# Two transformer blocks on one core: norms and residuals by token halves at every border, a reordered front, and overflow tables built later

## The edit

It has five parts.

1. **Borders.** The last down tile of a feed-forward runs by token halves (half 0 for both row groups `j`, then half 1) and signals `y_half` after half 0; the last tile of the mixer's output projection signals likewise. `post_norm_act` and `post_norm_dve` go half by half, each with its own square, root, reciprocal, gain and residual.
2. **Front norms.** The first norm's strips are split between ACT and DVE, and PE waits strip by strip. The residual after the output projection goes by halves on `y_half`, and the norm before the router uses the half-by-half functions of the layers.
3. **Attention.** Two score buffers, maxima and sums. PE does the second token tile before the GLA state matmuls, and the GLA output after `scores(0)`; the GLA norm moves into the rounds.
4. **Overflow tables.** The block count and `gT` come first; the tables follow after the first block's choice (`overflow_dve`), and SP alone waits for them.
5. **Store.** The output is written in two halves.

```diff
+            sp.wait_ge(sem("blocks"), 2)
             with sp.If(blocks > NE):
...
         def post_norm_act(act, half, p, done):
             for t in range(TT):
                 if t:
-                    act.wait_ge(sem("y_gained"), p + 1)
+                    done()
+                else:
+                    act.wait_ge(sem("y_half"), p + 2)
+                nc.scalar.activation(xn[:, t, :], y_ps[:, t, :], ACT.Square, accum_out=ss[:, t:t + 1])
+                act.drain()
+                nc.scalar.activation(ss[:, 2 + t:3 + t], ss[:, t:t + 1], ACT.Sqrt, bias=bias, scale=scale)...
...
         def post_norm_dve(dve, p):
-            nc.vector.tensor_tensor(y_gain[:, 1, :], y_ps[:, 1, :], post_gain[:], ALU.mult)...
-            nc.vector.tensor_tensor(y_gain[:, 0, :], y_ps[:, 0, :], post_gain[:], ALU.mult)
-            dve.wait_ge(sem("branch_rms"), 2 * p + 2)
-            nc.vector.reciprocal(ss[:, 2:4], ss[:, 2:4])
             for t in range(TT):
+                dve.wait_ge(sem("branch_rms"), 2 * p + t + 1)
+                nc.vector.reciprocal(ss[:, 2 + t:3 + t], ss[:, 2 + t:3 + t])
+                nc.vector.tensor_tensor(y_gain[:, t, :], y_ps[:, t, :], post_gain[:], ALU.mult)
+                dve.drain()
                 nc.vector.scalar_tensor_tensor(out=x[:, t, :], in0=y_gain[:, t, :], ...
...
+        def u_strip(pe, i, k):
+            pe.wait_ge(sem("u_bank57" if k & 2 else "u_bank46"), i * 4 + k // 4 * 2 + k % 2 + 1)
...
         def win1_pe(pe):
-            pe.wait_ge(sem("u_ready"), 1)
-            feature(pe, 0, 6)
+            feature(pe, 0, 2, lambda k: u_strip(pe, 0, k))
...
             token(pe, 0, 7)
+            pe.wait_ge(sem("qk_rms"), 2)
+            token(pe, 1, 0)
             pe.wait_ge(sem("v_tok"), 1)
...
+            token(pe, 2, 1)
+
+        def gla_out_pe(pe):
             pe.wait_ge(sem("gla_step"), 4)
...
             scores(0)
+            gla_out_pe(pe)
+            pe.wait_ge(sem("scores_read"), 1)
+            scores(1)
             for r in range(3):
+                if r == 1:
+                    pe.wait_ge(sem("heads_out_rms"), 1)
                 for n, ks in SLICES_OF[r]:
...
+                if r == 0:
+                    gla_mean_pe(pe)
+                    pe.wait_ge(sem("scores_read"), 2)
+                    scores(2)
...
         def attention_dve(dve):
+            read(0)
+            gla_out_dve(dve)
+            for r in range(3):
                 if r == 0:
-                    gla_norm_dve(dve)
+                    read(1)
                 dve.wait_ge(sem("exps"), r + 1)
...
+                if r == 0:
+                    read(2)
+                    gla_norm_dve(dve)
...
+        def wout1_dve(dve):
+            for t in range(TT):
+                if t:
+                    multiplied(dve, T_WOUT1 + 3, 0)
+                else:
+                    dve.wait_ge(sem("y_half"), 1)
+                nc.vector.tensor_tensor(xn[:, t, :], y_ps[:, t, :], gmod[:, 0, :], ALU.mult)
+                dve.drain()
+                nc.vector.tensor_tensor(x[:, t, :], x[:, t, :], xn[:, t, :], ALU.add)...
...
+            nc.vector.tensor_copy(itmp[:, P + 3:P + 4], more[:, 3, 0:1]).then_inc(sem("blocks"), 1)
+            dve.wait_ge(sem("router_mm"), 3)
+            nc.vector.tensor_copy(gT[0:NE, :], bank(2, TOK)[0:NE, :]).then_inc(sem("router_step"), 1)
+
+        def overflow_dve(dve):
...
             choose_bias(slice(0, 1))
+            overflow_dve(dve)
             with dve.Fori(0, blocks) as b:
...
+            if last:
                 for t in range(TT):
+                    for j in range(2):
+                        ins = half(j, t)
+                    if t == 0:
+                        ins.then_inc(sem("y_half"), 1)
...
+            sp.wait_ge(sem("x_half"), FINAL - 1)
+            sp.dma_start(rows[:, 0, :], x[:, 0, :]).then_inc(sem("stored"), 16)
             sp.wait_ge(sem("x_new"), FINAL)
-            sp.dma_start(out.rearrange("a (t p) d -> p (a t) d", p=P), x[:]).then_inc(sem("stored"), 16)
+            sp.dma_start(rows[:, 1, :], x[:, 1, :]).then_inc(sem("stored"), 16)
```

More of the change, by code:

```diff
@@ L524, in split_token_tile @@
                                     k == 0, k == KT - 1, False)
+                if last and t == 0:
+                    ins.then_inc(sem("y_half"), 1)
             ins.then_inc(sem("split_mm"), 1)
@@ L1067, in attention_dve, with read @@
         def attention_dve(dve):
-            for r in range(3):
+            def read(r):
+                S, mx = S_of[r % 2], mx_of[r % 2]
                 dve.wait_ge(sem("scores"), r + 1)
+                if r == 2:
+                    dve.wait_ge(sem("probs_turned"), 1)
                 mask = mask_qk[:].unsqueeze(1).to_broadcast([P, 4, P])
@@ L1239, in wout1_pe @@
             for n in range(1, 4):
-                token_tile(pe, T_WOUT1 + n, 0,
-                           [bank(2 * t + n // 2, 2, W)[:, n % 2, :] for t in range(TT)], yT)
+                landed(pe, T_WOUT1 + n, 0)
+                w = wcols(T_WOUT1 + n)
+                for t in range(TT):
+                    for k in range(KT):
+                        ins = nc.tensor.matmul(bank(2 * t + n // 2, 2, W)[:, n % 2, :], yT[:, k, t * P:(t + 1) * P],
+                                               w[:, k, :], start=(k == 0), stop=(k == KT - 1))
+                    if n == 3 and t == 0:
+                        ins.then_inc(sem("y_half"), 1)
+                ins.then_inc(w_used, 1)
         def moe_residual_dve(dve):
@@ L1740, in ffn_down_pe, with half @@
             wh, wl = (w[k3].rearrange("p (j n) -> p j n", n=D) for w in (WH, WL))
-            for j in range(2):
-                for t in range(TT):
-                    ts = slice(t * P, t * P + P)
-                    for h in range(2):
-                        hs = slice(512 * h, 512 * h + 512)
-                        ins = passes_mm(ps[:, 2 * t + h, :], wh[:, j, hs], wl[:, j, hs], HH[:, par, j, ts],
-                                        HL[:, par, j, ts], False, False, last and j == 1, True)
+            def half(j, t):
+                ts = slice(t * P, t * P + P)
+                for h in range(2):
+                    hs = slice(512 * h, 512 * h + 512)
+                    ins = passes_mm(ps[:, 2 * t + h, :], wh[:, j, hs], wl[:, j, hs], HH[:, par, j, ts],
+                                    HL[:, par, j, ts], False, False, last and j == 1, True)
+                return ins
+            if last:
+                for t in range(TT):
+                    for j in range(2):
+                        ins = half(j, t)
+                    if t == 0:
+                        ins.then_inc(sem("y_half"), 1)
+            else:
+                for j in range(2):
+                    for t in range(TT):
+                        ins = half(j, t)
             ins.then_inc(sem("tile_mm"), 1)
@@ L2750, in _ @@
             if upto >= 2:
[L2751 removed]
+                rms_pe(pe, 1)
                 router_pe(pe)
```

187 lines of the change are left out of this document (81 added, 106 removed).

## The program it belongs to

```python
# first block
u  = rms(x) * (1 + scale(c)) * g + shift(c)
x  = x + gate1(c) * (mixer(u) @ w_out)          # mixer: attention, block attention, GLA, RG-LRU
u2 = rms(x) * (1 + scale2(c)) * g2 + shift2(c)
x  = x + gate2(c) * moe(u2)                     # router, top 4 of 32 experts, SwiGLU
# second block, twice
h = h + 0.5 * rmsnorm(swiglu(rmsnorm(h, ffn1_pre), gate, up, down), ffn1_post)
h = h + rmsnorm(mixer2(rmsnorm(h, mix_pre)), mix_post)
h = h + 0.5 * rmsnorm(swiglu(rmsnorm(h, ffn2_pre), gate, up, down), ffn2_post)
```

## Baseline

| what | us |
|---|---|
| median of 3 runs (lowest, highest) | 3052.09 (3050.87, 3056.59) |
| the profiled execution, its own time | 3047.45 |
| its span, first to last instruction | 3045.8 |
| PE busy (matmul) | 2831.9, 93% of the span |
| weight loads of PE | 2072.7, 68% |
| DVE busy | 1221.8, 40% |
| ACT busy | 948.1, 31% |
| mean granted TensorE clock | 0.969 of 2.4 GHz |

### Its profile

How to read it: one execution, slowest core, us unless ns; L and a number is a source line. 1 busy time by engine, 2 the same in 40 slices (tenths; PEclk the granted TensorE clock), 3 DMA queues, 4 the chain that set the end, 5 groups by cost and what they waited for, 6 DMA issues and landing times. The chain is left out here.

```text
span 3045.8 us, 46060 instructions
## 1 busy us (share of the span) xinstructions
PE 2831.9 (93%) x18389; PEld 2072.7 (68%) x18389; DVE 1221.8 (40%) x1620; ACT 948.1 (31%) x1200; POOL 67.4 (2%) x130
## 2 busy tenths in 40 slices
PE   7877999999999999999899999899799899998898
PEld 4654444343434333399888988799799789888897
DVE  2544111111111111164574736544544764555544
ACT  2211111111111111153422555444443333462443
POOL 3001000000000000010000000100100000000000
PEclk9986999999999999999999999899899999999999
DMA  7483999999999999975333624455565345335452
GB/s 268 153 317 113 409 419 417 419 417 418 418 418 418 417 418 417 406 232 182 124 119 113 193 93 137 140 180 165 164 213 179 91 124 158 120 111 166 159 192 71
DMA packets 321671, 737.71 MB, mean 242 GB/s; under 512 B 14200, under 2 KB 234928, under 8 KB 283648
## 3 DMA queue, kind: packets, MB, share of 16 engines
q1 hardware_dynamic: 316768, 726.71, 64.9%
q0 software_dynamic: 4768, 9.12, 1.3%
HBM read 734.73 MB, written 1.05 MB: 242 GB/s over the span
## 5 line engine op out<-in xcount | busy, mean ns | idle before, releaser
L1438 PE MATMUL ps<-u_upper,w_lower 128*128 128x256 f32 x1984 | 524.5, 284 | 0.8 <-DVEq L2335 0.8
L480 PE MATMUL ps<-arena,ring 128*128 128x256 f32 x2304 | 513.3, 383 | 4.3 <-DVE arena L384 4.3
L480 PEld LDWEIGHTS ps<-arena,ring 128*128 128x128 f32 x2304 | 439.5, 192 | 65.6 <-DVE arena L384 4.4
L1438 PE MATMUL ps<-u_upper,w_upper 128*128 128x256 f32 x1408 | 402.0, 286 | 3.2 <-DVE u_lower L1834 3.2
L1438 PE MATMUL ps<-u_lower,w_upper 128*128 128x256 f32 x1408 | 400.9, 285 | 0.0
L1828 DVE TENSOR_TENSOR w_lower<-ring,w_upper 128x2048 fp32r<-128x2048 f32 x128 | 293.3, 2292 | 215.9 <-ACT w_upper L1793 215.9
L1475 PE MATMUL ps<-arena 128*64 128x512 f32 x1632 | 365.9, 599 | 13.9 <-DMA arena<-in_exp_w_up 13.9
L1438 PEld LDWEIGHTS ps<-u_upper,w_lower 128*128 128x128 f32 x1984 | 369.2, 193 | 1.6 <-DVEq L2335 1.6
L1590 DVE TENSOR_SCALAR arena<-ps 128x512 f32<-128x512 f32 x34 | 23.5, 692 | 789.9 <-PE ps L1475 789.9
L1793 ACT ACTIVATE w_upper<-ring 128x2048 fp32r<-128x2048 f32 x128 | 244.6, 1911 | 195.8 <-PE ps L1438 195.7
L1475 PEld LDWEIGHTS ps<-arena 128*64 128x64 f32 x1632 | 110.4, 137 | 252.1 <-issue 197.9
(11 more groups left out here) (583 smaller groups left out, 3436.2 us busy)
## 6 DMA issues: line engine op xcount, KB each, us to landing
arena<-in_exp_w_up SPq DMA_DIRECT2D x204, 1024.0 KB, 20.2
ring<-in_exp_w_down SPq DMA_DIRECT2D x136, 1024.0 KB, 22.4
ring<-in_w_in SPq DMA_DIRECT2D x75, 1024.0 KB, 5.8
ring<-in_exp_w_up SPq DMA_DIRECT2D x68, 1024.0 KB, 24.1
ring<-in_ffn_w_gate SPq DMA_DIRECT2D x44, 1024.0 KB, 5.5
ring<-in_ffn_w_up SPq DMA_DIRECT2D x44, 1024.0 KB, 5.4
ring<-in_ffn_w_down SPq DMA_DIRECT2D x44, 1024.0 KB, 4.8
ring<-in_ada_w SPq DMA_DIRECT2D x24, 1024.0 KB, 11.1
```

The lines of the kernel that those rows point to most:

```text
L480: ins = nc.tensor.matmul(bank(b, 2, TOK)[:, m, :], w[:, k, m * P:(m + 1) * P], rhs[:, k, :], start=(k == 0 and (part is None or (part == 0 ...
L1438: ins = nc.tensor.matmul(out_, w_ if w_is_lhs else x_, x_ if w_is_lhs else w_, start=start and n == 0, stop=stop and n == 2, skip_group_ch ...
```

## On the chip

Change in run time: -1.7%.

| | before | after |
|---|---|---|
| median of all runs shown with the result, us | 3053.88 (3050.87 to 3056.59, 4 runs) | 3003.87 (2995.25 to 3005.07, 4 runs) |
| ratio, 95% interval | | 0.9831 [0.9813, 0.9849] |
| the profiled execution, its own time, us | 3047.45 | 3004.99 |
| its span, us | 3045.8 | 3003.3 |
| mean granted clock | 0.969 | 0.972 |

The change took off 50.0 us by the medians (45.7 forecast), but only 42.5 us by the two profiled spans. Five later executions of the same kernel gave 2993.22 to 3003.57. All nine times of after have a median of 3002.75, and later kernels are held against that.

What follows compares the result with a forecast made beforehand. PE, busy 93% of the span, was taken as the bound, with the expert loop set by DMA. Front 35.6, borders 6.6 and 1.2, store 2.3 sum to 45.7: 3052.09 - 45.7 = 3006, range 2991 to 3017.

Steps and rivals of the forecast that it cites:

- four signs of being wrong: New DVE wait ahead of attention's second transposes; clock above 0.5 between router and experts; border waits still 7 us; loop over 1010.
- first strips: First norm: PE may start after one strip instead of eight; gain 3.2 us.
- token tiles: Front: the second token tile fills PE's wait, gain 7.5 us; GLA output moved behind the first scores, 2.7 us.
- attention rounds: Attention: slices end at about 161.7 and two buffers let the third round proceed beside them; gain 3.7 us.
- DVE rival: DVE bounds attention, rounds stay as long after the last slice: 6 us less gain, 3012; chance 0.15.
- Output projection to router: Front: half 0 complete earlier and norm by halves, so the router ends 14.4 us after the last matmul; gain 8.4 us.
- clock rival: Clock rises earlier: bias and pick take half, 7.1 us less, first slices some 2; 2997; chance 0.15.
- Overflow tables: Front: tables no longer stand ahead of the copy of gT that PE awaits; gain 10.1 us.
- Borders: Half-by-half post norm: 1.65 us at each of four borders inside layers, 6.6 in all; 1.2 between layers.
- Store: End: last x 1.3 us earlier, and the remaining half store takes 3.0 instead of 4.0 us; 2.3 in all.
- swallowed the front's gain: Rival: first block's weights not there when PE comes 35.6 us earlier, front's gain lost, 3042; chance 0.05.
- stayed at the lower level: Rival: expert loop starts and stays at 1.2 GHz, each block costs 28 us, from two on slower, 3062; chance 0.02.

Runs made afterwards that it cites:

- e2_gla: Changed kernel with GLA state matmuls and GLA output back in their old places, two score buffers kept; 3010.7 us, ratio 0.9863.
- e6_front: Changed kernel with the GLA norm behind the third round's products and the expert bias split behind the first block's choice; 2995.4 us, ratio 0.9813.
- e4_fill: Changed kernel plus unused matmuls where PE waits at the borders, 12 ahead of a layer's first transposes, 10 ahead of the others; 2996.0 us, ratio 0.9817.
- e10_fill: e9_fill with 8 fillers directly ahead of the mixer's 7.23 us wait instead of 7 misplaced, and 8 at a layer's end; 2980.8 us, ratio 0.9762.
- e7_fillf: Changed kernel plus fillers in three front waits: 3 ahead of the transposes behind the output projection, 2 ahead of rank, 2 of bias matmuls; 2988.0 us, ratio 0.9788.
- e1_tables: Changed kernel with the overflow tables made on DVE ahead of the copy of gT again; 3009.4 us, ratio 0.9856.
- e5_gain: Changed kernel with DVE's post gain let go after ACT's Square of the half, not after its Sqrt; 2997.3 us, ratio 0.9812.
- e9_fill: Changed kernel with e4_fill's fillers cut to 6, 5, 5, plus 6 at a layer's end and 7 in the mixer; 2987.2 us, ratio 0.9780.

## Looking back

### Why the prediction was right, and where it was off

The forecast was 3006, the median 3003.87. Of the four signs of being wrong that I had named, three came in part: the wait of 3.23 us ahead of the second transposes, a granted clock above 0.50 around the router (1.00 over 212 to 214, in it, and over 220 to 222, behind it), and a loop longer than 1010 us, by 0.9. The fourth, borders that still wait 7 us, did not come. Step by step, by the profiles:

| step | forecast | measured | from |
|---|---|---|---|
| first strips | 3.2 | 2.9 | 39.85 to 36.98 |
| token tiles and GLA output (first scores, with the strips) | 13.4 | 13.1 | 141.00 to 127.94 |
| attention rounds | 3.7 | 2.5 | value matmuls 15.6 earlier, less 13.1 |
| value matmuls to the end of the router | 8.4 | 14.6 | 62.6 to 48.0 |
| router's end to the first up slice | 10.1 | 9.2 | 34.3 to 25.1 |
| front | 35.6 | 39.4 | 280.92 to 241.54 |
| loop keeps its length | 0 | -1.0 | 1009.9 to 1010.9 |
| four inner borders | 6.6 | 7.6 | 7.05 to 5.16 each |
| border between layers | 1.2 | 1.0 | 12.69 to 11.66 |
| last matmul to the end | 2.3 | 2.8 | 10.05 to 7.24 |
| sum | 45.7 | 49.8 | |

The steps add to 49.8, the medians differ by 50.0; that these agree so closely is luck, as single times of one kernel differ by 10 us. The profiled spans differ by 42.5, as that execution had 7.0 us more of busy time behind the loop for the same work. The forecast's hit is in part luck too: the largest step gave 6.2 us more than I had added up, two gave 1.2 and 0.9 less, and the median of before came out 1.8 us above the 3052.09 from which I had started.

Three of the steps were undone by a run of their own: the token tiles, the overflow tables and the borders. The first strips, the second score buffer, the norm before the router and the store were not; their sizes are read from the rows of the two profiles.

- **Token tiles** held to 0.3 us. Without the strips they gave 10.2, and e2_gla confirms them from the other side (11.7 at the first scores, 10.55 at the first up slice). The wait of 5.71 went and no other came in its place.
- **Attention rounds** gave less, by the sign I had named: PE waits 3.23 us on DVE ahead of the second transposes. DVE runs the GLA norm (150.72 to 155.65) ahead of these products. That is 1.2 of the 6 us of the DVE rival. Behind this wait stand the last three slices, so the last ended at 165.06, not at 161.7. That no more was lost is luck: I had priced the 12 transposes behind it at the lower level, 2.8 us, and they took 1.53. e6_front, without the wait, has its last slice end at 163.58, held up by the weights: the microsecond by which I let the first tile land sooner is shown by no run.
- **Output projection to router is the mis-sized term**: 8.4 forecast (its own terms, 22.9 less 7.3 and 7.04, give 8.5), 14.6 measured. I had kept the lengths of before: the projection's 20.88 us, which held, the way from the value matmuls to it, and the router's 7.04. From the value matmuls to the last projection matmul it took 36.9 us, 39.7 before: the value matmuls ran at 2.4 GHz now (0.66 us for the first four, 1.13 before). From that matmul to the router's end it took 11.1, not 14.4: the router itself needed 4.34, and 3.8 to 4.5 in every changed kernel. Before, PE stood still for 3.80 us ahead of the router, which ran at 0.50 throughout; now it comes straight from the transposes, and the clock was at 1.00 over 212 to 214. Part of the clock rival came true here: 2.7 us at the router and 2.8 ahead of it.
- **But not where I had placed it.** The bias and the pick kept 7.19 and 7.09 us, at 0.50. The Trainium skill (TensorE: Matmul & The Clock Gate, What's actually happening) says that activity releases the throttle. The fillers of e4_fill, e10_fill and the bias matmuls of e7_fillf agree; the stretches of e7_fillf in which the clock falls with PE busy for 2.00 of 2.00 us do not, and no run here shows what decides there.
- **Overflow tables**: 10.1 forecast, 10.0 by e1_tables. In the change itself 0.9 less arrives, since DVE reads the logits only at 218.34, 1.9 us behind the router's end: its own bias split stands ahead of them. I had walked the queue for the loads of these biases and not for the split's 2.45 us. e6_front takes that back.
- **Borders**: 5.16 instead of the 5.4 forecast, 11.66 instead of 11.5. The mechanism, DVE's queue with half 0's pre norm behind half 1's residual, is what the rows show and e5_gain confirms.
- **Store**: the issue row of after reads

```profile
out<-x_res SPq DMA_DIRECT2D x2, 512.0 KB, 2.6
```

so a half saves 1.4 us of 4.0, where I took 1.0. The Trainium skill (DMA: Bandwidth & Descriptors, Anatomy of one DMA) states its fixed part of some 2.0 us for transfers that GpSimd issues, while this store is issued by SP. The estimate of 1.2 from it was nearer than mine, but the rows, 4.0 and 2.6, leave, as an estimate, a fixed part of 1.2 us (twice 2.6 less 4.0).

The loop neither swallowed the front's gain (it took 1.0 us longer) nor stayed at the lower level: the clock was at 1.00 some 4 us behind the first up slice.

### What to carry to other kernels

Follow each gain to the end of the next stage before counting it, and walk the engine's whole queue there: both waits that gave gain back here were a short piece of DVE's own work ahead of what PE needed. Price each matmul by the clock it will have after the change, not the one it had. And where PE must wait some us ahead of dense work, filling the wait with matmuls nobody reads, a little shorter than the wait, was worth more here (18.6 us) than the rearranged borders (7 to 9).

### What the runs showed of the hardware that I had not expected

- The same kernel differs by 10 to 12 us from run to run (2993.22 to 3005.07). In its two profiles PE's busy time behind the loop differs by 7.9 us and the clock's loss by 8. At one wait inside the first layer the clock fell in one profile and stayed up in the other, and over the runs that have it the length of that wait (2.42 to 2.96 us) does not tell which.
- The clock fell from 1.00 to 0.50 while PE was busy for 2.00 of 2.00 us, in e7_fillf at the end of the router's 128x32 matmuls and in the pick's 128x64; the same pick ran at 1.00 in the loop.
- One f32 matmul of 512 columns is two records, 0.875 us in all at 2.4 GHz.
- At the back edge of the layer loop ACT stood still for 5.47 to 5.92 us in every run, whatever the edit. PE stood still for 2.48 us in after, and for 0.60 in e9_fill, which has fillers there.
